# The log-gate prefix sums of a bidirectional gated recurrence, moved from GpSimd to VectorE

### Which function is being tuned?

```python
def _hgrn_gates(a, lb):
    logf = jnp.log(lb + (1 - lb) * jax.nn.sigmoid(a))
    k = (1 - lb) * jax.nn.sigmoid(-a)
    return _heads(k), _heads(logf)

def _final_state(k, v, logf):            # context, forward and backward
    cum = jnp.cumsum(logf, axis=1)
    return jnp.einsum('blhk,blhv->bhkv', k * jnp.exp(cum[:, -1:] - cum), v)

def _hgrn_scan(q, k, v, logf, s0):       # latent tokens, forward and backward
    def step(s, inp):                    # one chunk of 64 tokens
        qc, kc, vc, gc = inp
        b = jnp.cumsum(gc, axis=2)
        o = jnp.einsum('bhtk,bhkv->bhtv', qc * jnp.exp(b), s)
        rel = jnp.exp(jnp.where(lower_tri, b[:, :, :, None, :] - b[:, :, None, :, :], -jnp.inf))
        scores = jnp.einsum('bhtk,bhtsk,bhsk->bhts', qc, rel, kc)
        ...
```

### What does the change do?

The sums of direction 0 of the context scan run on VectorE in the steps of units 5 and 6 (four levels each), the products `ckd` on VectorE in the steps of units 10 and 11, and the sums of the mixer on VectorE, one level at a time, at the head of the step after ScalarE's exponentials of that level. GpSimd only issues DMAs in these loops. The operations and their operands are the same.

```diff
--- before.py
+++ after.py
@@ -878,6 +878,8 @@
                              xt[:, :, q * 512:(q + 1) * 512]).then_inc(fin["dma"], 16)
             sy.wait_ge(fin["dma"], 16 * 4)
 
+        EXP_AT = (8, 10, 12, 13, 14, 15, 16, 17, 18)
+
         def halves(ap, m):
 
             return ap.rearrange("p h (n s m) -> p (h n) s m", s=2, m=m)
@@ -908,38 +910,8 @@
                         n = ew_before(m) - (m // KB + 1)
                         ada_gpsimd(po, ada_sum[m // KB], ada_prod[n % 3], filt * (3 * ADA_EW) + (WIDE + ew_before(m) + 1),
                                    filt * (3 * (ADA_EW - 1)) + (3 + n))
-            with po.Fori(0, PAIRS) as it:
-                po.wait_ge(cs["init"], it + 1)
-                po.wait_ge(cs["log"], it * 2 + 1)
-                for lv in range(LEVELS):
-                    ctx_level(po, nc.gpsimd, 0, lv, cs["sum"], it)
-                for d in range(2):
-                    po.wait_ge(cs["exp"], it * 2 + (d + 1))
-                    po.wait_ge(cs["k"], it * 2 + (d + 1))
-                    nc.gpsimd.tensor_tensor(ckd[:, d], ck[:, d], cexp[:, d], ALU.mult).then_inc(cs["kd"], 1)
-
-
+            po.wait_ge(cs["exp"], 2 * PAIRS)
             po.dma_start(mask[:].rearrange("p a c -> p (a c)"), i["t_mask"]).then_inc(msk_in, 16)
-            with po.Fori(0, PAIRS) as it:
-                po.wait_ge(xs["init"], it + 1)
-                po.wait_ge(xs["log"], it * 2 + 2)
-                for lv in range(LEVELS):
-                    m = 1 << lv
-                    shape = [P, SEQ // m, m]
-                    for d in range(2):
-                        upto, behind = halves(xa[:, d], m), halves(xe[:, d], m)
-
-                        tot = upto[:, :, d, m - 1:m] if d == 0 else upto[:, :, 1, 0:1]
-                        other = upto[:, :, 1, m - 1:m] if d == 0 else upto[:, :, 0, 0:1]
-                        po.wait_ge(xs["exp"], it * 18 + (2 * lv + d + 1))
-                        if lv:
-                            po.wait_ge(xs["sum"], it * 32 + (4 * lv + 2 * d - 2))
-                        nc.gpsimd.tensor_tensor(behind[:, :, d, :], behind[:, :, d, :], other.to_broadcast(shape),
-                                                ALU.add).then_inc(xs["sum"], 1)
-                        po.wait_ge(xs["sum"], it * 32 + (4 * lv + 2 * d + 1))
-                        nc.gpsimd.tensor_tensor(upto[:, :, 1 - d, :], upto[:, :, 1 - d, :], tot.to_broadcast(shape),
-                                                ALU.add).then_inc(xs["sum"], 1)
-
             po.wait_ge(xs["mix"], 1 + PAIRS)
             po.dma_start(dfty[:], i["t_dft"]).then_inc(ys["tab"], 16)
             with po.Fori(0, PAIRS) as it:
@@ -1348,7 +1320,6 @@
                 nc.scalar.activation(states[:, bass.ds(it, 1)].rearrange("p a n c -> p (a n c)"), bank[6][:], ACT.Copy
                                      ).then_inc(cs["stout"], 1)
 
-            EXP_AT = (8, 10, 12, 13, 14, 15, 16, 17, 18)
             with ac.Fori(0, PAIRS) as it:
                 un = Units(U_HG, it, 20)
 
@@ -1620,11 +1591,21 @@
                             scalar=column(mods[:, 3], it * 4 + k, 0),
                             in1=hx_hi[:, bass.ds(it * 4 + k, 1), :].rearrange("p a c -> p (a c)").bitcast(F32),
                             op0=ALU.add, op1=ALU.subtract).then_inc(nx["lo"], 1)
+                    if j in (5, 6):
+                        if j == 5:
+                            ve.wait_ge(cs["log"], it * 2 + 1)
+                        for lv in range(4 * (j - 5), 4 * (j - 4)):
+                            ctx_level(ve, nc.vector, 0, lv, cs["sum"], it)
                     if j in (8, 9):
                         if j == 8:
                             ve.wait_ge(cs["log"], it * 2 + 2)
                         for lv in range(4 * (j - 8), 4 * (j - 7)):
                             ctx_level(ve, nc.vector, 1, lv, cs["sumb"], it)
+                    if j in (10, 11):
+                        d = j - 10
+                        ve.wait_ge(cs["exp"], it * 2 + (d + 1))
+                        ve.wait_ge(cs["k"], it * 2 + (d + 1))
+                        nc.vector.tensor_tensor(ckd[:, d], ck[:, d], cexp[:, d], ALU.mult).then_inc(cs["kd"], 1)
                     if j == 2:
                         ve.wait_ge(cs["stout"], it + 1)
                         nc.vector.memset(csum[:], 0.0).then_inc(cs["init"], 1)
@@ -1676,7 +1657,26 @@
                     else:
                         nc.vector.tensor_copy(cross[:], scores).then_inc(xs["pred"], 1)
 
+                def sums(lv):
+
+                    m = 1 << lv
+                    shape = [P, SEQ // m, m]
+                    for d in range(2):
+                        upto, behind = halves(xa[:, d], m), halves(xe[:, d], m)
+                        tot = upto[:, :, d, m - 1:m] if d == 0 else upto[:, :, 1, 0:1]
+                        other = upto[:, :, 1, m - 1:m] if d == 0 else upto[:, :, 0, 0:1]
+                        ve.wait_ge(xs["exp"], it * 18 + (2 * lv + d + 1))
+                        if lv:
+                            ve.wait_ge(xs["sum"], it * 32 + (4 * lv + 2 * d - 2))
+                        nc.vector.tensor_tensor(behind[:, :, d, :], behind[:, :, d, :], other.to_broadcast(shape),
+                                                ALU.add).then_inc(xs["sum"], 1)
+                        ve.wait_ge(xs["sum"], it * 32 + (4 * lv + 2 * d + 1))
+                        nc.vector.tensor_tensor(upto[:, :, 1 - d, :], upto[:, :, 1 - d, :], tot.to_broadcast(shape),
+                                                ALU.add).then_inc(xs["sum"], 1)
+
                 for j in range(20):
+                    if j - 1 in EXP_AT[:LEVELS]:
+                        sums(EXP_AT.index(j - 1))
                     if j >= 11:
                         keys(j - 11)
                     rest_unit(ve, un, j + AHEAD)
```

### What did one profiled run look like?

One profiled execution on the slowest core, in us unless ns is written; L12 is line 12 of the kernel. 1 busy time (PEld: TensorE's weight loads), 2 busy tenths in 40 slices (PEclk: granted clock), 3 DMA queues, 4 the chain that ended last, 5 costly groups with the idle time before them and its releaser, 6 DMA issues.

```text
span 3476.6 us, 53155 instructions
## 1 busy us (share of the span) xinstructions
PE 3237.3 (93%) x19595; PEld 2868.4 (83%) x19595; DVE 2116.1 (61%) x2554; ACT 1251.8 (36%) x1594; POOL 371.8 (11%) x283
## 2 busy tenths in 40 slices
PE   4676999999999999999998999898998999999998
PEld 2444788888888888888877998888988999999998
DVE  5987474664755756644337657776555655555556
ACT  4333322122222222222225776663334444434444
POOL 2765000000000000000001323331000000000000
PEclk7566999999999999999999999999999999999999
DMA  4665354454566666643323454444545555555554
GB/s 175 211 218 184 105 174 136 142 181 127 158 199 199 218 213 216 209 158 97 93 88 98 151 154 131 127 128 142 162 134 168 170 182 181 185 182 182 180 183 132
DMA packets 439114, 562.56 MB, mean 162 GB/s; under 512 B 17699, under 2 KB 395068, under 8 KB 438144
## 3 DMA queue, kind: packets, MB, share of 16 engines
q1 hardware_dynamic: 433952, 547.11, 49.9%
q0 software_dynamic: 1888, 8.19, 0.7%
q10 hardware_dynamic: 3200, 6.29, 0.5%
HBM read 553.14 MB, written 8.39 MB: 162 GB/s over the span
## 4 chain that ended last, share of the span: by engine, by line
PE 78%; DVE 11%; issue 5%; POOL 2%; ACT 2%; DMA 1%; SPq 0%; DVEq 0%; POOLq 0%; ACTq 0%
PE bank L389 24%; PE bank L390 24%; PE bank L391 24%; DVE w_lo L379 2%; PE bank L623 1%; DVE ada_raw L604 1%; PE bank L1036 1%; DVE states L604 1%; DVE lk L1657 1%; PE bank L1178 1%; PE bank L1189 1%; DVE xn L445 1%; POOL ctot L894 1%; POOL csum L892 1%; PE bank L1148 1%
## 5 line engine op out<-in xcount | busy, mean ns | idle before, releaser
L379 DVE TENSOR_TENSOR w_lo<-raw,w_hi 128x1024 fp32r<-128x1024 f32 x736 | 915.5, 1248 | 1003.6 <-ACT w_hi L374 1003.4
L374 ACT ACTIVATE w_hi<-raw 128x1024 fp32r<-128x1024 f32 x736 | 775.4, 1057 | 1408.1 <-PE bank L391 1391.8
L389 PE MATMUL bank<-h_hi,w_hi 128*128 128x512 f32 (+1 forms) x2816 | 960.4, 341 | 23.4 <-DVE h_lo L457 19.6
L390 PE MATMUL bank<-h_lo,w_hi 128*128 128x512 f32 (+1 forms) x2816 | 960.4, 341 | 0.0
L391 PE MATMUL bank<-h_hi,w_lo 128*128 128x512 f32 (+1 forms) x2816 | 954.5, 339 | 0.0
L389 PEld LDWEIGHTS bank<-h_hi,w_hi 128*128 128x128 f32 x2816 | 533.0, 189 | 86.8 <-issue 17.2
L391 PEld LDWEIGHTS bank<-h_hi,w_lo 128*128 128x128 f32 x2816 | 535.6, 190 | 62.5
L390 PEld LDWEIGHTS bank<-h_lo,w_hi 128*128 128x128 f32 x2816 | 534.3, 190 | 61.8
L389 PE MATMUL bank<-g_hi,w_hi 128*128 128x512 f32 (+1 forms) x1408 | 479.0, 340 | 5.4 <-DVE g_lo L753 4.7
L390 PE MATMUL bank<-g_lo,w_hi 128*128 128x512 f32 (+1 forms) x1408 | 478.7, 340 | 0.0
L391 PE MATMUL bank<-g_hi,w_lo 128*128 128x512 f32 (+1 forms) x1408 | 476.1, 338 | 0.0
(11 more groups left out here) (238 smaller groups left out, 3343.6 us busy)
## 6 DMA issues: line engine op xcount, KB each, us to landing
raw<-in_ffn_w_dram SPq DMA_DIRECT2D x528, 512.0 KB, 3.6
ada_raw<-in_ada_w_dram SPq DMA_DIRECT2D x192, 512.0 KB, 4.4
raw<-in_w_in_dram SPq DMA_DIRECT2D x176, 512.0 KB, 3.8
ada_wide<-in_ada_w_dram SPq DMA_DIRECT2D x96, 512.0 KB, 4.5
raw<-in_w_out_dram SPq DMA_DIRECT2D x32, 512.0 KB, 4.2
spec<-spec_spill POOLq DMA_DIRECT2D x8, 768.0 KB, 7.7
spec_spill<-spec_out ACTq DMA_DIRECT2D x4, 1280.0 KB, 9.2
xin<-in_x_dram SPq DMA_DIRECT2D x1, 2048.0 KB, 12.5
```

The costliest lines, as they stand in the source:

```text
L374: nc.scalar.activation(w_hi[un.slot(j)][:], raw[un.slot(j)][:], ACT.Copy).then_inc(hi_done, 1)
L379: nc.vector.tensor_tensor(w_lo[un.slot(j)][:], raw[un.slot(j)][:], w_hi[un.slot(j)][:].bitcast(F32), ALU.subtract).then_inc(lo_done, 1)
L389: nc.tensor.matmul(o, w_hi[slot][:, c0:c0 + P], hi, start=start, stop=False, skip_group_check=True)
L390: nc.tensor.matmul(o, w_hi[slot][:, c0:c0 + P], lo, start=False, stop=False, skip_group_check=True)
```

### How fast was the old version?

| what | before |
|---|---|
| median of three runs | 3475.05 us |
| the profiled execution's own time | 3478.36 us |
| its span in the trace | 3476.6 us |
| TensorE busy | 3237.3 us (93%) |
| VectorE busy | 2116.1 us (61%) |
| ScalarE busy | 1251.8 us (36%) |
| GpSimd busy | 371.8 us (11%) |
| context scan, one head pair | 41.6 us (four in a row) |
| mixer, one head pair | 81.9 us (four in a row) |
| TensorE waiting for `ckd`, two pairs (1912 to 1997 us) | 6.4 us in 4 waits |
| one `w_lo`, 128x1024, in the first feed-forward | 1.225 us median |
| one `w_lo` beside GpSimd's sums (context, mixer) | 1.63 to 1.69 us |

### Faster or slower?

The kernel now needs 0.52% more time.

The changed kernel takes 3494.93 us (median of five runs, 3493.61 to 3497.37) against 3475.05 us before: ratio 1.0052, 95% interval 1.0037 to 1.0067, so it is about 0.5% slower. The profiled execution took 3497.37 us, its span in the trace is 3495.6 us.

A forecast was written before the change was run, and what follows sets the result against it. TensorE was taken to set the pace of both loops, held up by late operands: ckd in the context scan, VectorE in the mixer. 3475 + 20 (context scan) - 2 (mixer) = 3493 us, range 3480 to 3506.

The forecast's parts named there:

- The first link: Context scan, each pair: direction 0's sums on VectorE delay xn, ScalarE's rounding and direction 1's logs, by about 2.4 us.
- The second link: Context scan: VectorE finishes ckd of direction 0 8.6 us after direction 1's sums start; TensorE waits some 6 us longer.
- About +5 us a pair: Context scan: TensorE waits some 6 us longer for direction 0 but no longer for direction 1; +20 us for four.
- GpSimd's disturbance pays for nearly all of the added work: Mixer: a VectorE step, 4.35 us beside GpSimd and 3.08 alone, comes to 4.7 with four sums of about 0.4 us.
- A gain of 2 us: Mixer in all: -0.5 us a pair, -2 us in total.
- the head of the pair: Mixer, each pair: levels 0 and 1 come about 1 us earlier; -0.5 us a pair was taken.

### Why was the prediction right?

The main cause of the slowdown is that TensorE, in each of the four head pairs of the context scan, waits for the product `ckd` of direction 0 (keys times exponentials), which VectorE reaches late in its own list. TensorE's waits for `ckd` grew from 9.3 to 29.0 us in all. Behind them it works at the lower of its two clocks: the transposes of that product and the weight unit after them took 20.44 us over the four pairs instead of 15.89. The context scan became 25.4 us longer, the mixer 5.3 us shorter, and the kernel went from 3475.05 to 3494.93 us. With the mixer's sums alone moved to VectorE the kernel took 3470.64 us, 0.9985 of before (0.9972 to 0.9998).

- **The first link, sums of direction 0 that hold up the scaling, the rounding and so the logs of direction 1: right.** A slip of 2.4 us was forecast; ScalarE's idle time before the rounding is 2.48 us. With the second four levels moved behind the scaling that idle time was 0.46 us and the context scan 6.8 us shorter; the time, 3489.90 us, could not be told from that of the change.
- **The second link, `ckd` of direction 0 behind everything that stands ahead of it on VectorE: right.** Forecast were 8.6 us from the start of direction 1's sums to its end, measured 8.26. With this one product a step earlier, and the same work on VectorE, the kernel took 3482.74 us, 1.0019 of before (1.0006 to 1.0033) against 1.0052 (1.0037 to 1.0067). So the place of this one product in VectorE's list costs 14.4 us of the context scan's 25.4, and the load does not explain them. The other 11.0 us stayed; how much of them is order and how much load, no run separates fully.
- **"About +5 us a pair", +20 us for four: too small by 5.4 us; a term was missing.** It counted the wait alone, and the waits did grow by 4.9 us a pair (19.7 / 4). Left out was what a long wait does to the granted clock. After the change it was 0.50 in the 2.5 us behind the wait of 7.18 us and 0.69 in the next 3 us, and the transposes of `ckd` and the weight unit behind them took 5.16 us there instead of 3.22 at the full clock. In the kernel before the clock stayed at 1.00 in two of the four pairs and fell in the other two, so that the change added 4.6 us in all, 1.1 us a pair. With TensorE filled with transposes of the identity, so that 0.85 to 1.07 us of the wait were left, the clock stayed at 1.00, the context scan was 7.6 us shorter and the kernel took 3483.95 us, with `ckd` no earlier. The Trainium skill, page "TensorE: Matmul & The Clock Gate", section "HAM oscillation — how this bites in real kernels", describes a loop that drops to the low clock in every tile because each tile has a wait; the trace agrees, with a granted clock of 0.93 over each of the third and fourth pairs against 1.00 in the third pair before.
- **The mixer, "GpSimd's disturbance pays for nearly all of the added work": right, and more than that.** A step of VectorE was forecast at 4.7 us and takes 4.67. A gain of 2 us was forecast, 5.3 came. The mis-sized term is the head of the pair: of the gain of about 1 us that was seen there, half was set off against the longer steps. The trace shows 0.8 us from the start of a pair to the first keys (30.07 us against 30.84), and no loss behind it: from the first keys to the last scores VectorE takes 38.30 us against 38.57. Four full steps grew by 0.9 us together (18.67 against 17.80 us), and the step after them, in which GpSimd's last sums still disturbed it before, fell from 4.35 to 3.08 us. (Those figures are of the third pair after the change and the second before.) TensorE's waits for VectorE in the whole mixer fell with it, from 27.6 to 21.8 us. The four pairs became 1.4, 0.7, 2.0 and 1.2 us shorter; the third alone gained another 0.95 us behind the last scores, and why is not shown. Of seven kernels with the changed mixer six took 325.6 to 327.1 us for it and one 332.6 us, in one execution each, so the 5.3 us are not sharp; the times with the mixer's sums alone moved (0.02 to 0.28% below before) agree with them.
- The missing 5 us in the context scan and the missing 3 us in the mixer have opposite signs. That 3493 us came so near to 3494.93 is owed in part to this.

That GpSimd and VectorE disturb each other, on which the sum for the mixer stands, is shown with the products put back on GpSimd (3484.81 us): a sum of VectorE that met such a product took 1.49 us and ended 0.28 us after it, the next one 0.42 us. In the mixer the multiplications for the decayed keys took 757 ns on average beside GpSimd's sums and take 417 ns without them. The Trainium skill, page "SBUF — State Buffer", section "Who interferes with whom", says that a VectorE instruction with two SBUF inputs contends with a GpSimd instruction that reads SBUF; the trace agrees with it in this pair of lines.

### What carries over to other kernels?

Before work is moved onto an engine that has idle time, ask where in that engine's list it lands and who waits for what stands behind it: here VectorE's busy time rose by 10 us to 2126, and more than half of the context scan's loss (14.4 of 25.4 us) went when one product stood a step earlier, whose operands had been ready 3.9 us before VectorE came to it. Put what another engine waits for ahead of what only keeps a lead, even where this moves a single small instruction. And price a new long wait of TensorE twice, as time and as the slower clock behind it, for which the rows of the same kernel at either clock give the figure. Read them over all repetitions of the loop: two of the four pairs here had the slower clock before the change already.

### What did the runs show of the hardware?

- With `ckd` of direction 0 a step earlier the wait was 3.9 us, and the granted clock still fell, to 0.79 and 0.60 in the two stretches around transposes and unit 11, which took 4.74 us there. Over the four pairs they took 19.88 us, against 20.44 us with waits of 7.2 to 7.4 us and 12.9 us at the full clock. So shortening the wait gave back the wait, and hardly the clock.
- A wait of the same length can leave the clock alone or not. In the kernel before, waits of 1.85 and 1.84 us in the first and fourth pairs were followed by the lower clock (0.77 and 0.52 in the 4.9 us behind the latter), while the wait of 1.84 us in the third pair left it at 1.00. With the mixer's sums alone moved, the code of the context scan unchanged, it fell in the third pair only (0.73 and 0.57 in the 4.9 us behind a wait of 1.84 us). What decides it is not shown.
- Twenty transposes ahead of a wait of 5.24 us did not hold the clock (0.50 behind it); 58 of them, with 0.85 us of waiting left, did (1.00).
- The 128x128 transposes of the identity ran at 0.112 to 0.117 us each back to back (6.49 us for 58, 2.34 us for 20), although each shows as about 0.27 us busy: they overlap. The 5.5 us first planned for 20 had taken the single duration.
